# A hybrid streaming-encoder block on eight cores: second chunk's own x loaded early, distance bias built on VectorE, last norm's weights spread by a product, an eighth of a query quarter kept

## Chip, cores and metric

The kernel runs on 8 cores of one Trainium2 chip, one launch, with the same program on every core and different slices of the sequence. The metric is the device time of the slowest core in microseconds (us). Everything is float32. Engines: TensorE (PE) does matrix products, VectorE (DVE) and ScalarE (ACT) work on elements, GpSimd (POOL) issues the expert gathers, SyncE (SP) issues nearly all other transfers, in the order of its program.

## What is computed

One block over 1024 tokens of width 1024, cut to what matters here:

```
h    = rmsnorm(x, g1);  proj = h @ w_in
hg   = HGRN2 recurrence, 4 heads x 128, chunks of 64      # needs all earlier tokens
sw   = windowed attention, 8 heads x 64, own and previous chunk:
       s = q k^T / 8 - slope[head] * |distance|           # the distance bias
       p = softmax with a sink logit per head
x    = x + concat(hg, sw) @ w_out
h2   = rmsnorm(x, g2);  q = h2 @ wq                       # 8 heads x 256
       top 16 of 128x128 key pairs per head and token -> 128 experts per token
x    = x + sum_k gate_k * gelu(h2 . u[idx_k]) * v[idx_k]
out  = rmsnorm(x, final_g)
```

A core owns two chunks of 64 tokens (own chunk 0 and 1) and recomputes the recurrence over the tokens before them.

## The kernel before

The program is written out by hand for each engine: a list of calls (`slot(5)`, `cap(4)`, ...) fixes each engine's order, semaphores tie the engines together. There is no scheduler, so what stands behind a waiting instruction on its engine waits too.

**First part (about 0 to 150 us).** Eight blocks of 128 tokens (`ORDER`) go through the input projection. This part handles blocks 0 to 3, which end with own chunk 0: projections (L1487 "forgets", L1500 "values", L1591/L1592 query and gate, L1608/L1612 window projections), the recurrence, the windowed attention (`window_scores`, `window_probs`), the output projection (L1727), the query products (L1766) and the first top-16 lists.

**Second part (about 150 us to the end).** The experts: 128 slots, 64 for each own chunk. For slot n, `gather(n)` on POOL (L435) fetches one row pair u|v of 8 KB for each of 128 partitions (1 MB), `slot(n)` on DVE (L832) multiplies with the normed rows and sums, ACT does gelu, gate and a diagonal (L1265, L1268, L1271), PE adds the weighted v rows into PSUM (L1809, semaphore `vd`). A partition's two halves hold the two halves of a row's 1024 columns, so a [64 x 1024] tensor lies as [128 x 512]. The buffers form a ring: five up to slot 55, nine from 56 on; a gather waits until its buffer's former slot is done on PE. Between the slots the engines work through blocks 4 to 7 for own chunk 1, whose slots begin at 64.

**SP's list.** `load` is L264, for every transfer into the core. `alibi_in(g)` loads the distance bias of own chunk g, already multiplied by the slopes, [128 x 4 x 128] (256 KB), into `st`; because `st` is also the scratch of the silu, SP waits for `silu` g+1 first. `squares_input` loads x for the row sums of squares, `x_block` the transposed x. `queries_in(k)` loads the quarter `QUARTER[k]` of the query matrix as 8 row slices of [128 x 512]; k = 1 and k = 6 are the same quarter, the first into `gates_mem`, the second into `wzi[:, 0]`. `own_x(g)` loads the core's own x for the residual: `xs[0]` is a tile of its own, `xs[1]` is `rz`, a part of `gates_mem` that is in use until the last block's gates are done, so SP waits for `f` = 8. `last_gain_in` loads the last norm's weights into `gf` (= `ez`, also `gates_mem`), repeated over all tokens by the host, 256 KB.

**Who uses them.** `window_scores(g)` on DVE (L577 to L581) adds the bias to the scores; its first call stands behind `decayed(0, 0)`, its second between slots 6 and 7. `gf` is read when own chunk 0 is finished (L684, before slot 69) and by `second_chunk_finish` (L689). `xs[1]` is added on PE by `x_joined` and read by DVE in `first_x(1)` (L637).

Of the kernel before, what the change touches and what calls it, by code (L numbers as in the profile page):

```python
# [6 lines left out]
P = 128  # L7
# [7 lines left out]
D = 1024  # L15
# [31 lines left out]
LANDED = [16 * BUFFER[:s + 1].count(BUFFER[s]) for s in range(PH * TOPK)]  # L47
QUARTER = [0, 1, 2, 3, 3, 0, 1, 2]
# [13 lines left out]
def shape_constants():  # L62

    t = np.arange(P)
    ident = np.eye(P, dtype=np.float32)
    later = (t[:, None] > t[None, :]).astype(np.float32)
    halves = later * (t[:, None] // T == t[None, :] // T)
    later[0] = 1.0
    pair = (t[:, None] % T == t[None, :] % T).astype(np.float32)
    u = np.arange(T)  # L70
    sums = np.zeros((T, LEVELS + 1, T), np.float32)
    level = np.zeros((T, LEVELS + 1, T), np.float32)
    for n in range(LEVELS):
# [12 lines left out]
    far = np.abs(q + T - j).astype(np.float32)  # L86
    alibi = np.zeros((SW_KV, T, 2, 2, 2 * T), np.float32)
    for g in range(SW_KV):
        for odd in range(2):
            for i in range(2):  # L90
                alibi[g, :, odd, i] = -slopes[g * GROUP + 2 * i + odd] * far
    first = alibi.copy()
    first[..., :T] = -1e30
    alibi, first = (v.reshape(P, GROUP, 2 * T) for v in (alibi, first))
    iota = np.tile(np.arange(TOPK, dtype=np.float32), (P, 1))
    shared = {"c_tables": np.concatenate([ident, pair, later, halves], 1), "c_iota": iota,
              "c_levels": np.concatenate([sums.reshape(T, -1), level.reshape(T, -1)], 1)}
    return shared, np.stack([first, alibi]), np.stack([alibi, alibi])
# [44 lines left out]
def build(nc, a):  # L143
    with ExitStack() as ctx:
# [8 lines left out]
        tables, ones = sb("tables", [P, 4, P]), sb("ones", [P, P])  # L153
# [5 lines left out]
        tiny, unit, undo = sb("tiny", [P, 1]), sb("unit", [P, 1]), sb("undo", [P, 1])  # L159
# [25 lines left out]
        mix_sw = sb("mix_sw", [P, HG, T])  # L185
        qg = sb("qg", [P, HW])
        xs_a = sb("xs", [P, HW])
# [4 lines left out]
        h2_a = sb("h2", [P, D])  # L192
        diag = sb("diag", [P, DIAGS, T])
# [29 lines left out]
        wq_of = [wq_a, wq_b, wq_c, w_gate, w_gate, wq_a, wzi[:, 0], wzi[:, 1]]  # L223
        natural = [wout[:, (k + HG) % BLOCKS, :] for k in range(BLOCKS)]
# [22 lines left out]
        L = {n: sem(n) for n in ("g1_in wz0_in wz1_in wz2_in wz3_in wi0_in wi1_in wi2_in wi3_in lb_in q_in gate_in swq_in swkv_in tables_in levels_in sink_in alibi_in "  # L247
# [6 lines left out]
        S = {n: sem(n) for n in ("lexp lbd lbp lb own own_sb xn ss ms rs ready xg xp z cap ex f logf suf esuf acc kd i vp stp part qg e_silu x_silu silu "  # L254
# [7 lines left out]
        def _(sp):  # L262
# [125 lines left out]
            own_x(0)  # L388
            levels_in()
            alibi_in(0)  # L390
# [9 lines left out]
            queries_in(2, 1, DC)  # L400
            queries_in(3)
            alibi_in(1)
# [6 lines left out]
            own_x(1)  # L409
# [56 lines left out]
        def _(dve):  # L466
# [27 lines left out]
            def constants():  # L494
                v.memset(tiny[:], LOG_FLOOR)
                v.memset(unit[:], LN_SCALE)
                v.memset(undo[:], float(np.log(LN_SCALE)))
                v.memset(ones[:], 1.0)
# [182 lines left out]
            def first_chunk_finish():  # L681
                inverse_norm(2, B_ACC[0])
                dve.wait_ge(L["gf_in"], 16)
# [415 lines left out]
        def _(act):  # L1099
# [157 lines left out]

            def gate_exps(k):
# [177 lines left out]
            peer_scores(5)  # L1436
            slots(65, 67)
# [30 lines left out]
        def _(pe):  # L1468
# [34 lines left out]

            def bounds_spread():
                pe.wait_ge(S["lbd"], 2)
                mm(bank(B_LB), ones[:], lb_diag, start=True, stop=True).then_inc(S["lbp"], 1)
# [45 lines left out]
            def total_decays():  # L1552
# [3 lines left out]
                for h in range(HG):  # L1556
                    done = mm(bank(B_QT[1])[:, h:h + 1], acc[0:1, h * P:(h + 1) * P], ones[0:1, 0:1], start=True, stop=True)
# [193 lines left out]
            def peer_queries(k, lo=0, hi=HC):  # L1751

                if lo == 0:
                    pe.wait_ge(wq_in[{4: 3, 5: 0}.get(k, k)], 32 if k in (1, 2) else 16)
# [6 lines left out]
                for cc in range(lo, hi):  # L1761
                    if k % UNITS == 0 and cc == HC // 2 and lo < cc:
                        pe.wait_ge(S["hT"], 2 * (k // UNITS) + 2)
                    for half in range(2):
                        for par in range(2):
                            done = mm(bank(B_Q)[par * T:(par + 1) * T, 0:2 * P], hT[:, cc, half, :],  # L1766
                                      wq_of[k][:, half * HC + cc, par * 2 * P:(par + 1) * 2 * P],
# [241 lines left out]
            peer_scores(5)  # L2009
            slots(64, 68)  # L2010
# [31 lines left out]
def lay_out(inputs):  # L2042
# [10 lines left out]
    shared, first, alibi = shape_constants()  # L2053
# [12 lines left out]
    shared["gf"] = by_halves(np.broadcast_to(arr("final_norm_g"), (T, D)))[0]  # L2066
# [4 lines left out]
    for c in range(NCORES):  # L2071
# [4 lines left out]
                     "alibi": first if c == 0 else alibi})  # L2076
# [16 lines left out]
```

## Time and profile before

| | |
|---|---|
| three timed runs | 578.14, 578.04, 574.24 us (median 578.04) |
| the profiled execution | 576.95 us, its slowest core's span 574.8 us (core 3) |
| spans of the 8 cores | 565.1 to 574.8 us |
| PE, DVE, ACT, POOL busy on core 3 | 450.4, 340.5, 225.9, 150.5 us |
| moved by DMA on core 3 | 174.67 MB, mean 304 GB/s |

All times below are of core 3, from the start of its span. The profile cuts the span in 40 slices of 14.4 us and gives the busy share of each engine and of the 16 DMA engines in each; the chain is the work that ended last, followed back from the end; a row of the timeline is start, duration, engine, line, operation and, in brackets, how long the engine had idled before it and for what.

### The profile page before, as it was taken

To read this page: it belongs to the slowest core of one execution; us is meant where nothing else is said; L and a number is where in the kernel's file an instruction comes from. 1 tells how busy PE (TensorE), PEld (TensorE's weight loads), DVE (VectorE), ACT (ScalarE), POOL (GpSimd) and SP (SyncE) were. 2 spreads that over 40 slices of the span, in tenths; PEclk is the share of its full clock that TensorE was granted. 3 is DMA by queue.
4 is the path that set the end of the run, shared out by engine and by line. 5 is a ranking of instruction groups with operands and counts; after the bars stand their busy time and mean duration, and the time that the engine had idled before them with its cause. 6 is when DMAs were issued, how large, how long until landed. Compare 5 with 4: busy or idle time off the path is not lost.

```text
span 574.8 us, 5659 instructions; the slowest of 8 cores (565.1 to 574.8 us)
## 1 busy us (share of the span) xinstructions
PE 450.4 (78%) x1808; PEld 169.7 (30%) x1808; DVE 340.5 (59%) x836; ACT 225.9 (39%) x592; POOL 150.5 (26%) x138
## 2 busy tenths in 40 slices
PE   3999999999999879988876885855855656665664
PEld 1443555546533333322233241310211121010111
DVE  2124478526669779868873569386466438634343
ACT  0224443302444855364663333524232432422223
POOL 0010210001333343232332271644243333334300
PEclk9999899998999999998897796866675685556678
DMA  7999644877899899989999999999999999999993
GB/s 216 336 326 328 218 129 146 269 232 242 268 329 333 282 331 340 338 294 333 330 336 341 345 331 327 339 342 339 340 340 324 330 342 347 344 340 331 322 343 137
DMA packets 26636, 174.67 MB, mean 304 GB/s; under 512 B 3760, under 2 KB 3760, under 8 KB 8944
## 3 DMA queue, kind: packets, MB, share of 16 engines
q0 software_dynamic: 18720, 134.23, 69.6%
q1 hardware_dynamic: 7808, 39.97, 21.3%
q8 instruction: 14, 0.23, 0.1%
q14 instruction: 14, 0.11, 0.1%
q10 hardware_dynamic: 80, 0.13, 0.1%
HBM read 173.79 MB, written 0.52 MB: 303 GB/s over the span
## 4 chain that ended last, share of the span: by engine, by line
DMA 42%; PE 32%; DVE 13%; ACT 7%; issue 3%; POOL 1%; SPq 0%; DVEq 0%; ACTq 0%; POOLq 0%
DMA pool<-peer_uv,rows 37%; PE ps L1487 6%; PE ps L1500 6%; DVE pool L832 5%; PE ps L1809 5%; DMA wout<-peer_uv,rows 3%; PE ps L1591 2%; PE ps L1766 2%; PE ps L1727 2%; PE ps L1608 1%; PE ps L1612 1%; ACT L1274 1%; DMA wzi<-w_z 1%; ACT diag L1271 1%; ACT wts L1268 1%
## 5 line engine op out<-in xcount | busy, mean ns | idle before, releaser
L1809 PE MATMUL ps<-pool,diag 128*64 128x512 f32 x384 | 127.7, 748 | 68.5 <-ACT diag L1271 68.3
L435 POOL DMA_INDIRECT pool<-peer_uv,rows x93 | 102.6, 1103 | 209.6 <-PE ps L1809 181.0
L1265 ACT ACTIVATE dots<-dots 128x1 f32<-128x1 f32 x128 | 26.0, 203 | 191.5 <-DVE pool L832 129.4
L832 DVE SCALAR_TENSOR_TENSOR pool<-pool,h 128x1024 f32<-128x1024 f32 x60 | 73.2, 1225 | 37.6 <-DMA pool<-peer_uv,rows 36.4
L1809 PE MATMUL ps<-wout,diag 128*64 128x512 f32 x128 | 55.4, 966 | 37.6 <-ACT diag L1271 37.6
L832 DVE SCALAR_TENSOR_TENSOR pool<-pool,xblk 128x1024 f32<-128x1024 f32 x36 | 44.2, 1229 | 46.6 <-DMA pool<-peer_uv,rows 46.4
L1809 PEld LDWEIGHTS ps<-pool,diag 128*64 128x64 f32 x384 | 22.9, 155 | 150.6 <-ACT diag L1271 135.2
L832 DVE SCALAR_TENSOR_TENSOR wout<-wout,xblk 128x1024 f32<-128x1024 f32 x28 | 34.3, 1225 | 39.5 <-DMA wout<-peer_uv,rows 39.5
L1487 PE MATMUL ps<-wzi,xblk 128*128 128x512 f32 x96 | 48.8, 651 | 10.5 <-DMA wzi<-w_z 9.3
L435 POOL DMA_INDIRECT wout<-peer_uv,rows x32 | 35.2, 1100 | 53.0 <-PE ps L1809 48.0
L1500 PE MATMUL ps<-wzi,xblk 128*128 128x512 f32 x96 | 47.2, 626 | 0.0
L1271 ACT ACTIVATE diag<-tables,wts 128x64 f32<-128x64 f32 x128 | 44.8, 350 | 4.2
L1268 ACT ACTIVATE wts<-gates,dots 128x1 f32<-128x1 f32 x128 | 38.0, 297 | 4.2
L1809 PEld LDWEIGHTS ps<-wout,diag 128*64 128x64 f32 x128 | 9.0, 189 | 79.9 <-ACT diag L1271 79.6
L1487 PEld LDWEIGHTS ps<-wzi,xblk 128*128 128x128 f32 x96 | 18.5, 204 | 36.7 <-issue 36.6
L1500 PEld LDWEIGHTS ps<-wzi,xblk 128*128 128x128 f32 x96 | 17.5, 195 | 25.9 <-issue 24.9
L1274 ACT ACT_TABLE_LOAD x16 | 20.5, 1283 | 0.3
L1265 ACT ACT_TABLE_LOAD x15 | 19.2, 1283 | 0.3
L420 POOL TENSOR_TENSOR wq_a<-wq_a,g1c 128x1024 f32<-128x1024 f32 x2 | 3.8, 1892 | 56.9 <-DMA wq_a<-xT 56.9
L507 DVE SCALAR_TENSOR_TENSOR gates_mem<-gates_mem 128x512 f32<-128x512 f32 x8 | 5.5, 687 | 20.9 <-ACT gates_mem L1118 20.9
L1106 ACT ACTIVATE wout<-wout 128x1024 f32<-128x1024 f32 x8 | 8.4, 1049 | 17.7 <-DMA wout<-x 17.7
L1487 PE MATMUL ps<-wzi,wq_a 128*128 128x512 f32 x32 | 15.2, 615 | 0.0
(283 smaller groups left out, 600.2 us busy)
## 6 DMA issues: line engine op xcount, KB each, us to landing
wout<-x SPq DMA_DIRECT2D x8, 512.0 KB, 14.4
wout<-w_out SPq DMA_DIRECT2D x2, 2048.0 KB, 14.8
wzi<-w_query SPq DMA_DIRECT2D x2, 2048.0 KB
xblk<-xT SPq DMA_DIRECT2D x6, 512.0 KB, 10.2
wzi<-w_z SPq DMA_DIRECT2D x4, 512.0 KB, 9.2
wzi<-w_i SPq DMA_DIRECT2D x4, 512.0 KB, 14.0
pool<-w_q SPq DMA_DIRECT2D x1, 2048.0 KB, 23.0
pool<-w_gate SPq DMA_DIRECT2D x1, 2048.0 KB, 28.1
```

The source lines that it names most:

```text
L435: pool.indirect_dma_start(rings[BUFFER[s]], None, a["peer_uv"], bass.IndirectOffsetOnAxis(ap=at, axis=0)).then_inc(uv_in[BUFFER[s]], 16)
L832: v.scalar_tensor_tensor(u[BUFFER[n]], u[BUFFER[n]], 1.0, h2[g], ALU.mult, ALU.mult, accum_out=dots[:, n:n + 1]).then_inc(S["dot"], 1)
L1265: s.step(f(dots[:, n:n + 1], dots[:, n:n + 1], ACT.Gelu))
L1268: s.step(f(wts[:, n % DIAGS:n % DIAGS + 1], gates[:, k, at:at + 1], ACT.Copy, scale=dots[:, n:n + 1]))
L1271: f(diag[:, n % DIAGS], pair[:, 0:T], ACT.Copy, scale=wts[:, n % DIAGS:n % DIAGS + 1]).then_inc(S["diag"], 1)
L1274: nc.scalar.preload_act_table_set("natural_log_exp_and_others")
L1487: done = mm(bank(B_Z[n]), xb[n][:, c, :], wzi[:, 0, c, :], start=(c == 0), stop=(c == DC - 1))
L1500: done = mm(bank(B_I), xb[n][:, c, :], wzi[:, 1, c, :], start=(c == 0), stop=(c == DC - 1))
L1591: mm(bank(B_PART[g])[0:T], own[:, c, :], w_q[:, c, :], start=(c == 0), stop=(c == DC - 1))
L1727: done = mm(bank(B_Y[g])[half * T:(half + 1) * T], mix[:, c, :], wout[:, part * HG + c, half * HW:(half + 1) * HW], start=(part == 1 and c ...
L1766: done = mm(bank(B_Q)[par * T:(par + 1) * T, 0:2 * P], hT[:, cc, half, :], wq_of[k][:, half * HC + cc, par * 2 * P:(par + 1) * 2 * P], sta ...
L1809: done = mm(bank(B_ACC[g])[half * T:(half + 1) * T], diag[:, n % DIAGS], vr[BUFFER[n]][:, half * HW:(half + 1) * HW], start=(m == 0), stop ...
```

## The change

Four edits.

- **Own x of chunk 1** gets a tile of its own (`xs` is [128 x 2 x 512]); `own_x(1)` stands directly behind `own_x(0)` and waits for nothing.
- **Distance bias.** The host gives the bare distances [128 x 128] (64 KB; 1e33 where a core has no previous chunk) and one slope for each partition and head ([128 x 4], 2 KB). `distances_in(g)` loads them into `far`, a part of `mix_sw`, and no longer waits for the silu; the second load waits for `y` = 1. `window_scores(g)` has one more VectorE operation that writes `far` times slope into `st`.
- **Last norm's weights.** One row of 4 KB is loaded into partition 0. `gain_spread` on PE, behind `peer_scores(5)`, multiplies a row of ones (row 0 of `later`) with its two halves, which puts them on all partitions; `gain_kept` on ACT, behind its `peer_scores(5)`, copies the result to `gf`.
- **One slice kept.** Of the quarter that k = 1 and k = 6 share, row slice 3 stays in `gates_mem` and is read there by k = 6 (`query_weights`); the load for k = 6 leaves it out and is made in two pieces.

To make room, `ones` lies in `h2_a`, and three small constants share a tile.

```diff
+KEPT = 3
-        xs_a = sb("xs", [P, HW])
+        xs_a = sb("xs", [P, 2, HW])
+        slope = sb("slope", [P, GROUP])
+        far = mix_sw[:, 0:2].rearrange("p h t -> p (h t)")
+        def query_weights(k, c):
+            return (wq_b if k == 6 and c == KEPT else wq_of[k])[:, c]
-        xs = [xs_a[:], rz]
+        xs = [xs_a[:, n] for n in range(2)]
-        gf = ez
+        gf, gf_row = ez, gates_mem[0:1, 0:D]
-            def alibi_in(g):
-                sp.wait_ge(S["silu"], g + 1)
-                load(st[:], a["alibi"][g], L["alibi_in"])
+            def distances_in(g):
+                if g > 0:
+                    sp.wait_ge(S["y"], 1)
+                load(far, a["c_far"][g], L["far_in"])
-                load(wq_of[unit][:, lo:hi], a["w_query"][QUARTER[unit]][:, lo:hi], wq_in[unit])
+                for to in (slice(0, KEPT), slice(KEPT + 1, DC)) if unit == 6 else (slice(lo, hi),):
+                    load(wq_of[unit][:, to], a["w_query"][QUARTER[unit]][:, to], wq_in[unit])
             def own_x(g):
-                if g > 0:
-                    sp.wait_ge(S["f"], BLOCKS)
                 load(xs[g], a["x_own"][g], L["xs_in"])
             def last_gain_in():
                 sp.wait_ge(S["f"], BLOCKS)
-                load(gf, a["gf"], L["gf_in"])
+                load(gf_row, a["gf"], L["gf_in"])
...
-                    dve.wait_ge(L["sink_in"], 16)
-                dve.wait_ge(L["alibi_in"], 16 * (g + 1))
+                    dve.wait_ge(L["sink_in"], 32)
+                dve.wait_ge(L["far_in"], 16 * (g + 1))
+                dve.wait_ge(S["silu"], g + 1)
+                s.step(v.tensor_tensor(st[:], far.unsqueeze(1).broadcast_to([P, GROUP, P]), slope[:].unsqueeze(2).broadcast_to([P, GROUP, P]), ALU.mult))
                 dve.wait_ge(S["SC"], g + 1)
...
+            def gain_kept():
+                act.wait_ge(S["gfp"], 1)
+                copy(gf, bank(B_XT[1])).then_inc(S["gf"], 1)
...
+            def gain_spread():
+                pe.wait_ge(L["gf_in"], 16)
+                pe.wait_ge(S["hT"], 4)
+                for half in range(2):
+                    done = mm(bank(B_XT[1])[half * T:(half + 1) * T], later[0:1, 0:T], gf_row[:, half * HW:(half + 1) * HW], start=True, stop=True)
+                done.then_inc(S["gfp"], 1)
```

SP's transfers between the first piece of `w_out` and its second, before (names are tile<-input; `wout<-x` are the inputs of the squares):

```order
L264 DMA wout<-w_out 128x4096
L264 DMA xs<-x_own 128x512
L264 DMA levels<-c_levels 64x896
L264 DMA st<-alibi 128x512
L264 DMA wout<-x 128x1024
L264 DMA xblk<-xT 128x1024
L264 DMA wout<-x 128x1024
L264 DMA wout<-w_out 128x4096
```

The same place of SP's list in the changed kernel:

```order
L274 DMA wout<-w_out 128x4096
L274 DMA xs<-x_own 128x512 x2
L274 DMA levels<-c_levels 64x896
L274 DMA mix_sw<-c_far 128x128
L274 DMA slope<-c_slope 128x4
L274 DMA wout<-x 128x1024
L274 DMA xblk<-xT 128x1024
L274 DMA wout<-x 128x1024
L274 DMA wout<-w_out 128x4096
```

One [128 x 512] transfer more stands ahead of `levels`, and the small distances with the slopes stand where the bias stood.

SP's last loads before:

```order
L264 DMA local_mem<-w_query 128x3584
L264 DMA pool<-w_query 128x4096
L264 DMA st<-alibi 128x512
L264 DMA local_mem<-subkeysT 128x512
L264 DMA xblk<-xT 128x1024 x2
L264 DMA wzi<-w_query 128x4096 x2
L264 DMA gates_mem<-gf 128x512
L264 DMA gates_mem<-x_own 128x512
```

And in the changed kernel:

```order
L274 DMA local_mem<-w_query 128x3584
L274 DMA mix_sw<-c_far 128x128
L274 DMA pool<-w_query 128x4096
L274 DMA local_mem<-subkeysT 128x512
L274 DMA xblk<-xT 128x1024 x2
L274 DMA wzi<-w_query 128x1536
L274 DMA wzi<-w_query 128x2048
L274 DMA wzi<-w_query 128x4096
L274 DMA gates_mem<-gf 1x1024
```

The second load for the bias moved ahead of the pool's query weights, the load for k = 6 is two pieces with 3584 of its 4096 columns, `gf` is one partition, and the own x is gone from the end.

DVE around `window_scores(1)`, before (L832 is a slot's product, L577 to L581 the scores):

```order
L832 SCALAR_TENSOR_TENSOR pool,dots<-pool,h2 128x1024
L577 SCALAR_TENSOR_TENSOR st<-ps,st 128x512
L578 TENSOR_REDUCE ssum<-st 128x4
L579 TENSOR_TENSOR ssum<-ssum,sink 128x4
L580 TENSOR_TENSOR esink<-sink,ssum 128x4
L581 TENSOR_TENSOR st<-st,ssum 128x512
L832 SCALAR_TENSOR_TENSOR pool,dots<-pool,h2 128x1024
```

And in the changed kernel:

```order
L845 SCALAR_TENSOR_TENSOR pool,dots<-pool,h2 128x1024
L586 TENSOR_TENSOR st<-mix_sw,slope 128x512
L590 SCALAR_TENSOR_TENSOR st<-ps,st 128x512
L591 TENSOR_REDUCE ssum<-st 128x4
L592 TENSOR_TENSOR ssum<-ssum,sink 128x4
L593 TENSOR_TENSOR esink<-sink,ssum 128x4
L594 TENSOR_TENSOR st<-st,ssum 128x512
```

One operation of [128 x 512] is added between slot 6 and the scores; the first call, behind `decayed(0, 0)`, gets the same one.

## Rows read from the trace of the kernel before

**Rows 1.** The page's 40 slices: busy tenths of PE and DMA, and GB/s.

```profile
PE   3999999999999879988876885855855656665664
DMA  7999644877899899989999999999999999999993
GB/s 216 336 326 328 218 129 146 269 232 242 268 329 333 282 331 340 338 294 333 330 336 341 345 331 327 339 342 339 340 340 324 330 342 347 344 340 331 322 343 137
```

**Rows 2.** The page: the chain that ended last, by engine.

```profile
DMA 42%; PE 32%; DVE 13%; ACT 7%; issue 3%; POOL 1%; SPq 0%; DVEq 0%; ACTq 0%; POOLq 0%
```

**Rows 3.** Windows: busy us (instructions) by engine, PEclk, DMA share, GB/s.

```profile
75.00:145.00 70.00, 69.88 (x422) 38.93 (x422) 41.41 (x117) 20.61 (x50) 4.17 (x4) 0.96 0.66 207
145.00:150.00 5.00, 4.80 (x55) 3.41 (x51) 4.47 (x16) 1.73 (x5) 2.64 (x3) 1.00 0.69 214
172.00:193.00 21.00, 18.88 (x84) 7.57 (x84) 20.15 (x44) 10.99 (x30) 7.89 (x7) 1.00 0.92 304
250.00:255.00 5.00, 4.61 (x14) 1.35 (x14) 4.86 (x18) 1.70 (x6) 2.72 (x2) 1.00 0.66 213
260.00:560.00 300.00, 204.85 (x728) 58.82 (x726) 178.78 (x440) 113.80 (x336) 102.00 (x94) 0.71 0.99 336
```

**Rows 4.** Timeline of SP's issues: start, us, transfer.

```profile
49.35 0.61 SPq L264 DMA_DIRECT2D xs<-x_own  x1
72.06 0.33 SPq L264 DMA_DIRECT2D st<-alibi  x1
125.98 0.33 SPq L264 DMA_DIRECT2D pool<-w_query  x1
141.71 0.33 SPq L264 DMA_DIRECT2D st<-alibi  x1
255.01 45.27 SPq L264 DMA_DIRECT2D wzi<-w_query  x2
300.32 0.44 SPq L264 DMA_DIRECT2D gates_mem<-gf  x1
300.81 0.52 SPq L264 DMA_DIRECT2D gates_mem<-x_own  x1
```

**Rows 5.** The page's queues (packets, MB, share) and issues (KB, us to landing).

```profile
q1 hardware_dynamic: 7808, 39.97, 21.3%
...
gates_mem<-gf SPq DMA_DIRECT2D x1, 256.0 KB, 17.6
...
levels<-c_levels SPq DMA_DIRECT2D x1, 224.0 KB, 20.5
```

**Rows 6.** Timeline of PE: its first need of `levels`, and the first level scores.

```profile
78.31 0.64 PE L1673 MATMUL ps<-levels,gates_mem 64*128 64x448 f32 x1
86.52 0.91 PE L1683 MATMUL ps<-local_mem 128*64 128x64 f32 x12
```

**Rows 7.** Timeline of DVE around the first and the second `window_scores`.

```profile
84.51 0.68 DVE L581 TENSOR_TENSOR st<-st,ssum 128x512 f32<-128x512 f32 x1
87.65 0.63 DVE L610 TENSOR_TENSOR local_mem<-ps,levels 64x448 f32<-64x448 f32 x1 [1.79 <-PE ps L1684]
92.22 0.69 DVE L588 TENSOR_TENSOR st<-st,ssum 128x512 f32<-128x512 f32 x1
172.09 1.23 DVE L832 SCALAR_TENSOR_TENSOR pool<-pool,h 128x1024 f32<-128x1024 f32 x1 [1.07 <-DMA pool<-peer_uv,rows]
```

**Rows 8.** Timelines of PE and ACT where the spread and its copy go.

```profile
372.70 1.08 PE L1809 MATMUL ps<-pool,diag 128*64 128x512 f32 x4 [1.27 <-ACT diag L1271]
...
102.62 0.59 ACT L1186 COPY swT<-ps 128x512 f32<-128x512 f32 x1 [2.16 <-PE ps L1648]
374.91 0.20 ACT L1265 ACTIVATE dots<-dots 128x1 f32<-128x1 f32 x1 [1.89 <-DVE wout L832]
```

**Rows 9.** Timeline of POOL: two gathers' issues.

```profile
163.10 0.94 POOL L435 DMA_INDIRECT pool<-peer_uv,rows  x1 [3.97 <-PE ps L1809]
164.31 1.90 POOL L435 DMA_INDIRECT pool<-peer_uv,rows  x1 [0.27 <-issue]
```

More of the change, by code:

```diff
@@ L86, in shape_constants @@
     far = np.abs(q + T - j).astype(np.float32)
-    alibi = np.zeros((SW_KV, T, 2, 2, 2 * T), np.float32)
+    slope = np.zeros((SW_KV, T, 2, 2), np.float32)
     for g in range(SW_KV):
@@ L90, in shape_constants @@
             for i in range(2):
[L91 to L94, printed above, removed]
+                slope[g, :, odd, i] = -slopes[g * GROUP + 2 * i + odd]
+    far = np.concatenate([far, far], 0)
+    first = far.copy()
+    first[:, :T] = 1e33
     iota = np.tile(np.arange(TOPK, dtype=np.float32), (P, 1))
     shared = {"c_tables": np.concatenate([ident, pair, later, halves], 1), "c_iota": iota,
+              "c_slope": np.ascontiguousarray(slope.reshape(P, GROUP)),
               "c_levels": np.concatenate([sums.reshape(T, -1), level.reshape(T, -1)], 1)}
-    return shared, np.stack([first, alibi]), np.stack([alibi, alibi])
+    return shared, np.stack([first, far]), np.stack([far, far])
 class Steps:
@@ L151, in build @@
         ps = ctx.enter_context(nc.psum_tensor("ps", [P, 8, 512], F32))
-        tables, ones = sb("tables", [P, 4, P]), sb("ones", [P, P])
+        tables = sb("tables", [P, 4, P])
         ident, pair, later, halves = (tables[:, n] for n in range(4))
@@ L158, in build @@
         iota = sb("iota", [P, TOPK])
-        tiny, unit, undo = sb("tiny", [P, 1]), sb("unit", [P, 1]), sb("undo", [P, 1])
+        fixed = sb("fixed", [P, 3])
+        tiny, unit, undo = (fixed[:, n:n + 1] for n in range(3))
         sink, esink = sb("sink", [P, GROUP]), sb("esink", [P, GROUP])
@@ L192, in build @@
         h2_a = sb("h2", [P, D])
+        ones = h2_a[:, 0:P]
         diag = sb("diag", [P, DIAGS, T])
@@ L245, in build @@
         OWN = slice(T, P)
-        L = {n: sem(n) for n in ("g1_in wz0_in wz1_in wz2_in wz3_in wi0_in wi1_in wi2_in wi3_in lb_in q_in gate_in swq_in swkv_in tables_in levels_in sink_in alibi_in "
+        L = {n: sem(n) for n in ("g1_in wz0_in wz1_in wz2_in wz3_in wi0_in wi1_in wi2_in wi3_in lb_in q_in gate_in swq_in swkv_in tables_in levels_in sink_in far_in "
                                  "wsw_in whg_in g2_in xs_in gf_in iota_in sk_in sk3_in out_sem").split()}
@@ L253, in build @@
         v_in = [sem(f"v_in{n}") for n in range(2)]
-        S = {n: sem(n) for n in ("lexp lbd lbp lb own own_sb xn ss ms rs ready xg xp z cap ex f logf suf esuf acc kd i vp stp part qg e_silu x_silu silu "
+        S = {n: sem(n) for n in ("gfp gf lexp lbd lbp lb own own_sb xn ss ms rs ready xg xp z cap ex f logf suf esuf acc kd i vp stp part qg e_silu x_silu silu "
                                  "swq swkv kv_sb QT qT KT kT TR swT SC s p pn PT pT OT mixsw carry Dp E QK hs at kdv state bt bt_sb "
@@ L388, in _ @@
             own_x(0)
+            own_x(1)
             levels_in()
-            alibi_in(0)
+            distances_in(0)
+            gains_in(slope[:], "c_slope", "sink_in")
             squares_input(5)
@@ L400, in _ @@
             queries_in(2, 1, DC)
+            distances_in(1)
             queries_in(3)
-            alibi_in(1)
             keys_in(12, 16, "sk3_in")
@@ L497, in constants @@
                 v.memset(undo[:], float(np.log(LN_SCALE)))
-                v.memset(ones[:], 1.0)
+                v.memset(ones, 1.0)
             def keys_and_forget(n, step):
@@ L682, in first_chunk_finish @@
                 inverse_norm(2, B_ACC[0])
-                dve.wait_ge(L["gf_in"], 16)
+                dve.wait_ge(S["gf"], 1)
                 v.scalar_tensor_tensor(xs[0], xs[0], xstat[:, 1, 2:3], gf, ALU.mult, ALU.mult).then_inc(S["fin"], 1)
@@ L1436, in _ @@
             peer_scores(5)
+            gain_kept()
             slots(65, 67)
@@ L1556, in total_decays @@
                 for h in range(HG):
-                    done = mm(bank(B_QT[1])[:, h:h + 1], acc[0:1, h * P:(h + 1) * P], ones[0:1, 0:1], start=True, stop=True)
+                    done = mm(bank(B_QT[1])[:, h:h + 1], acc[0:1, h * P:(h + 1) * P], ident[0:1, 0:1], start=True, stop=True)
                 done.then_inc(S["bt"], 1)
@@ L1753, in peer_queries @@
                 if lo == 0:
-                    pe.wait_ge(wq_in[{4: 3, 5: 0}.get(k, k)], 32 if k in (1, 2) else 16)
+                    pe.wait_ge(wq_in[{4: 3, 5: 0}.get(k, k)], 32 if k in (1, 2, 6) else 16)
                     if k > 0:
@@ L1766, in peer_queries @@
                             done = mm(bank(B_Q)[par * T:(par + 1) * T, 0:2 * P], hT[:, cc, half, :],
[L1767 removed]
+                                      query_weights(k, half * HC + cc)[:, par * 2 * P:(par + 1) * 2 * P],
                                       start=(cc == 0 and half == 0), stop=(cc == HC - 1 and half == 1))
@@ L2009, in _ @@
             peer_scores(5)
+            gain_spread()
             slots(64, 68)
@@ L2051, in by_halves @@
         return np.ascontiguousarray(v.reshape(-1, T, 2, HW).transpose(0, 2, 1, 3).reshape(-1, P, HW))
-    shared, first, alibi = shape_constants()
+    shared, first, far = shape_constants()
     w_in, wq = arr("w_in")[0], arr("peer_wq")[0]
@@ L2065, in lay_out @@
     shared["lb_logits"] = np.ascontiguousarray(arr("hg_lb_logits").reshape(2, HG, P).transpose(2, 0, 1).reshape(P, 2 * HG))
-    shared["gf"] = by_halves(np.broadcast_to(arr("final_norm_g"), (T, D)))[0]
+    shared["gf"] = arr("final_norm_g").reshape(1, D)
     shared["peer_uv"] = np.concatenate([arr("peer_u")[0], arr("peer_v")[0]], 1)
@@ L2075, in lay_out @@
         maps.append({**shared, "x": mine, "xT": turned, "x_own": by_halves(own),
-                     "alibi": first if c == 0 else alibi})
+                     "c_far": first if c == 0 else far})
     return maps
```

3 lines of the change are left out of this document (1 added, 2 removed).

## The prediction

> **What bounds the kernel now.** I read three views in this order: the 40 slices, the chain of work that ended last, and the windows around the places of the change. In the slices the reader is to see two regimes [rows 1]. For the first ten slices, some 145 us, PE stands at 9 tenths but for the very first, and DMA falls to 4 in between. From slice 19 on (about 259 us) DMA stands at 9 in every slice but the last, at 322 to 347 GB/s, while PE falls to 5 and 6. The chain gives 42% to DMA and 32% to PE [rows 2]. The windows sharpen this: between 75 and 145 us PE is busy 69.88 of 70.00 us and DMA 0.66; between 260 and 560 us DMA is busy 0.99 at 336 GB/s, PE only 205 of 300 us [rows 3]. Between them lies a mixed stretch: DMA mostly full, but with holes, 0.69 at 145 to 150 and 0.66 at 250 to 255, and a piece from 172 to 193 us in which VectorE works 20.15 of 21 us [rows 3].
>
> So a byte taken away after about 255 us shortens the time by its share of the DMA stream. A byte taken away before 150 us brings nothing as long as PE never waits for it, and work added to an engine costs only where that engine releases PE (before 150) or the ring of gathers without cover.
>
> **Part 1: bytes out of the full stretch (the term that counts).** The query loads for k = 6 and k = 7 are issued at 255.01 and, after the 45 us wait that row shows, at 300.3, gf at 300.32 and the second own x at 300.81 [rows 4]. All of it moves while DMA is at 0.99. Removed there: one slice of [128 x 512] floats, 262,144 bytes; own x, 262,144 bytes; gf, 262,144 less the 4,096 that remain. Together 786,432 - 4,096 = 782,336 bytes. At 336 GB/s [rows 3] that is 2.33 us. A second way: the queue of SP's loads took 21.3% of 574.8 us = 122.4 us for 39.97 MB [rows 5], 3.06 us for a MB, so 0.782 MB are 2.40 us. I take 2.4. What is late next does not change: the stream of gathers ends about 2.4 us sooner, and the tail behind it is untouched. The query load in two pieces costs SP one issue more, 0.33 to 0.61 us by the rows of single issues [rows 4], with the gf load behind it; nothing is in a hurry there, since gf is first read in the changed kernel near 372 us [rows 8].
>
> **Part 2: bytes moved into or out of the first 150 us.** The second bias was issued at 141.71 [rows 4]; it loses 192 KB, 0.6 us at 336 GB/s. But the five us from 145 to 150 have a hole of 0.31 of their time, 1.6 us, in DMA [rows 3], so the bytes lie ahead of a hole and I count 0; the upper bound is 0.6. The first bias loses its wait: it held SP until 72.06 [rows 4]. The loads behind it (x for squares, then x of block 5) come sooner, and PE, full without a gap, does not wait for them. The second load's new wait, for `y`, stands ahead of the query quarter issued at 125.98, which waited for the end of `part` 2 [rows 4]; in PE's program the products of `y` are made ahead of the last of `part` 2, so the older wait still ends last and the subkeys and x blocks queued behind on SP do not move. The own x now goes ahead of `levels`: 256 KB at the 336 GB/s of the full stretch are 0.8 us. `levels` was issued right behind the own x (49.35 + 0.61 = 49.96 [rows 4]) and landed 20.5 us later [rows 5], at about 70.5; PE needs it at 78.31 [rows 6]. If the squares' input that now follows at once (512 KB) and the distances (64 KB) share its time too, it is 832 KB or 2.5 us: landing at 73.0, still 5 us early. Cost 0. Without that cover each us late is a us on PE.
>
> **Part 3: one VectorE operation, twice.** The new product reads and writes [128 x 512] with spread operands; the nearest row is L588, 0.69 us [rows 7], with the step between two such operations 0.72. First call: it pushes the end of the scores' last operation from 84.51 + 0.68 = 85.19 to 85.91. PE's level scores, which wait for it, began at 86.52 [rows 6], and VectorE then idled 1.79 us ahead of L610 [rows 7]. Covered, with 0.6 us to spare on PE's side; cost 0, and 0.1 or 0.2 us if the wait for it adds to the step. Second call, between slots 6 and 7: VectorE idled 1.07 us for the gather ahead of slot 7 at 172.09 [rows 7], and 0.72 fits into that. Cost 0. It matters, because slot 7 opens the stretch in which VectorE has no gap, and its end sets the next gathers. If the cover were gone, 0.72 us on the ring.
>
> **A page's rule against this part.** One gather took 0.94 us to issue and the next, while VectorE was busy, 1.90 [rows 9]. The Trainium skill, page "SBUF — State Buffer", section "SBUF: two separate sides", warns that some VectorE operations lock the port that GpSimd needs to write a gather's descriptors. By that rule the second call could hold one issue for the difference of the two rows, 0.96 us, and the sum would be 1.4 instead of 2.4 if that lay on the path. By the rows it does not: the issue wait of one gather lies behind several that are still in flight, so I keep 0.
>
> **Part 4: the spread of gf.** On PE two products of [64 x 512], like the two of a slot, which take 1.08 us [rows 8], ahead of slot 64; PE idled 1.27 us there for ScalarE [rows 8]. On ScalarE one copy of [128 x 512], 0.59 us by L1186, ahead of slot 65, where it idled 1.89 us for VectorE [rows 8]. Both covered, and besides behind a ring of nine buffers in a stretch bound by DMA (DMA 0.99 [rows 3]); cost 0. `gain_spread` waits for the gf row: before, the 256 KB landed 17.6 us after the issue at 300.32 [rows 4, 5], so by 318, over 50 us before slot 64 at 372.70 [rows 8].
>
> **The sum.** 2.4 us less on the profiled execution's own 576.95 us (span 574.8): 574.6 us. That execution lies 1.1 us under the median of the timed runs, 578.04. The middle of all four executions is between 576.95 and 578.04, 577.5, and I forecast from there: 575.1 us.
>
> **Rivals.**
>
> - *More comes back.* The second bias counts after all, 0.6 us, and less traffic fills a hole; 3.0 us, 574.5. For it: 140 to 145 is near the first gathers. Against: VectorE's gapless piece from 172 and the hole at 250 to 255 [rows 3] lie behind it and swallow what was won before.
> - *The bytes were free.* The ring of gathers, not DMA, sets the cadence, and its slots end when they ended: 577.5. For it: POOL's rows say that each gather waited for PE's slot [rows 9]. Against: DMA at 0.99 for 300 us [rows 3]; POOL waits because the ring is full, not because PE is slow, as PE itself idles for ScalarE, and that for VectorE, and that for a gather [rows 7, 8].
> - *VectorE's cover fails* at slot 7: 0.72 us of the 2.4 go, 575.8.
> - *Slower: `levels` late.* The place is PE at 78.31. The squares' input, the distances and the second own x share the DMA engines with it. The price is one us for each us after 78.31; from a landing at 80.7 on, 10.2 us later than now, the kernel is slower than before. At 6 us after PE's need, 577.5 + 6 - 2.4 = 581.1. Against it: the extra bytes, 832 KB, are worth 2.5 us, not 10.2.
>
> **How the numbers follow.** The forecast of 2.4 us: 0.70. More comes back: 0.08. Cover fails: 0.08. Bytes free: 0.10. Slower: 0.04. The forecast's own range is 1.7 to 3.0 us off. The executions before lie between 574.24 and 578.14, so a median can be some 2 us off either way without any cause in the change; that and the cases from 3.0 us to 0 give 572.0 to 578.5. Only a difference of over 1%, 5.8 us, can be told from no change here. Faster by over 1% would need more than twice the sum: 0.05, out of the case in which more comes back and the spread between executions. Slower by over 1%: 0.03, out of the last case. Within 1%: 0.92.
>
> **What would show it.** Right: DMA still at 0.99 between 260 and 550 us at about 336 GB/s, about 173.5 MB moved (174.67 less 0.78 and less twice 0.197 for the biases), slots 64 and later some 2.4 us sooner against slot 50, the first slot at the same time as before; `levels` never named as what ended a wait; no wait of PE for gf. Part 3 is wrong if slot 7 starts over 0.3 us later than its gather landed. Wrong altogether: a new gap of PE before 150 us, or DMA below 0.97 after 260 us.

## The result, and the profile after

| | before | changed |
|---|---|---|
| median of 21 runs each | 576.72 us | 574.73 us |
| ratio, 95% interval | | 0.9961, 0.9945 to 0.9976 |
| profiled execution, spans of the cores | 565.1 to 574.8 us | 564.6 to 573.3 us |
| moved by DMA | 174.67 MB | 173.76 MB |

The ratio is 2.2 us less (1.4 to 3.2) on 576.72. The forecast was 575.1 us, 2.4 us less. Ratios leave disturbed executions out, in which some cores show a lower granted clock and the time is some per cent longer, so here and below they are not always those of the medians.

The 40 slices of the changed kernel (its slowest core, core 2), which answer to [rows 1], and below them its chain, which answers to [rows 2]:

```profile
PE   4999999999998889987776885655756766665674
DMA  8999823986899999999999999999999999999993
GB/s 231 326 334 328 274 87 134 306 269 205 302 279 338 288 309 343 336 314 309 326 340 348 340 297 334 340 346 338 341 316 340 335 338 339 349 334 333 338 322 116
...
DMA 39%; PE 38%; DVE 13%; ACT 6%; issue 2%; POOL 1%; SPq 0%; DVEq 0%; POOLq 0%; ACTq 0%
```

The two regimes are the same: PE full in the first part, DMA at 9 tenths to the end in the second. SP's queue of loads (packets, MB, share) and the windows of core 3 (columns as in [rows 3]):

```profile
q1 hardware_dynamic: 7954, 39.06, 20.8%
```

```profile
145.00:150.00 5.00, 5.00 (x35) 2.98 (x32) 3.52 (x10) 2.32 (x5) 0.96 (x2) 0.81 0.94 297
260.00:560.00 300.00, 205.77 (x752) 59.01 (x750) 178.40 (x434) 111.75 (x338) 99.07 (x93) 0.72 0.99 335
```

The columns from the end are PEclk, DMA share and GB/s. DMA is still at 0.99 between 260 and 560 us, and PE was busy without a gap from 75 to 145 us as before (69.84 of 70.00 us on this core). Its queue of loads carries 0.91 MB less, 39.97 to 39.06. SP's issues on core 3 of the changed kernel, which answer to [rows 4]:

```profile
48.91 1.07 SPq L274 DMA_DIRECT2D xs<-x_own  x2
50.02 1.67 SPq L274 DMA_DIRECT2D levels<-c_levels  x1
...
71.61 0.33 SPq L274 DMA_DIRECT2D xblk<-xT  x1
...
121.96 0.33 SPq L274 DMA_DIRECT2D mix_sw<-c_far  x1
125.27 0.33 SPq L274 DMA_DIRECT2D pool<-w_query  x1
...
250.84 45.65 SPq L274 DMA_DIRECT2D wzi<-w_query  x3
296.53 0.45 SPq L274 DMA_DIRECT2D gates_mem<-gf  x1
```

The wait for the silu is gone, the second distances go out at 121.96 and hold up nothing, and behind `gf` nothing follows. The added work, on core 2: the product's second call on VectorE, and the spread on PE with its copy on ScalarE.

```profile
163.69 1.23 DVE L845 SCALAR_TENSOR_TENSOR pool<-pool,h 128x1024 f32<-128x1024 f32 x1 [2.07 <-DMA pool<-peer_uv,rows]
...
164.84 0.69 DVE L586 TENSOR_TENSOR st<-mix_sw,slope 128x512 f32<-128x512 f32 x1
...
167.28 0.68 DVE L594 TENSOR_TENSOR st<-st,ssum 128x512 f32<-128x512 f32 x1
167.97 1.23 DVE L845 SCALAR_TENSOR_TENSOR pool<-pool,h 128x1024 f32<-128x1024 f32 x1
```

```profile
368.26 1.07 PE L1527 MATMUL ps<-gates_mem,tables 1*64 1x512 f32 x4
370.02 1.08 PE L1835 MATMUL ps<-pool,diag 128*64 128x512 f32 x4 [0.69 <-ACT diag L1288]
```

```profile
370.23 0.57 ACT L1273 COPY gates_mem<-ps 128x512 f32<-128x512 f32 x1
372.09 0.20 ACT L1282 ACTIVATE dots<-dots 128x1 f32<-128x1 f32 x1 [1.28 <-DVE wout L845]
```

Durations are as priced: 0.69, 1.07 and 0.57 us. PE and ScalarE still idle behind them. VectorE does not: in [rows 7] slot 7 (172.09) waited 1.07 us for its gather; here it starts with no wait right behind the scores, and the idle time lies ahead of slot 6.

### The profile page after: what moved, and what is told of

It is laid out like the page before. It is cut to its first block, busy times and chain, and to the rows that moved or that the text cites. A ratio compares the mean times of both kernels' runs of the same rounds, so it can differ in the third digit from the quotient of the medians.

```text
span 573.3 us, 5675 instructions; the slowest of 8 cores (564.6 to 573.3 us)
## 1 busy us (share of the span) xinstructions
PE 450.2 (79%) x1812; PEld 168.6 (29%) x1812; DVE 340.4 (59%) x838; ACT 225.1 (39%) x593; POOL 153.4 (27%) x138
## 2 busy tenths in 40 slices
DMA packets 26782, 173.76 MB, mean 303 GB/s; under 512 B 3905, under 2 KB 4161, under 8 KB 9090
## 3 DMA queue, kind: packets, MB, share of 16 engines
q1 hardware_dynamic: 7954, 39.06, 20.8%
## 4 chain that ended last, share of the span: by engine, by line
DMA 39%; PE 38%; DVE 13%; ACT 6%; issue 2%; POOL 1%; SPq 0%; DVEq 0%; POOLq 0%; ACTq 0%
DMA pool<-peer_uv,rows 35%; PE ps L1505 8%; PE ps L1518 7%; PE ps L1835 6%; DVE pool L845 5%; DMA wout<-peer_uv,rows 4%; PE ps L1617 2%; PE ps L1753 2%; PE ps L1792 2%; PE ps L1638 1%; PE ps L1634 1%; ACT L1291 1%; ACT diag L1288 1%; DMA wzi<-w_z 1%; ACT wts L1285 1%
## 5 line engine op out<-in xcount | busy, mean ns | idle before, releaser
L446 POOL DMA_INDIRECT pool<-peer_uv,rows x93 | 105.5, 1134 | 209.4 <-PE ps L1835 183.4
L1505 PE MATMUL ps<-wzi,xblk 128*128 128x512 f32 x96 | 49.3, 657 | 7.8 <-DMA wzi<-w_z 7.8
L1518 PE MATMUL ps<-wzi,xblk 128*128 128x512 f32 x96 | 49.8, 655 | 0.0
L446 POOL DMA_INDIRECT pool<-peer_uv,lead_row x1 | 1.2, 1162 | 56.1 <-DVE lead_row L764 56.1
```

Source lines behind the costliest of these rows:

```text
L446: pool.indirect_dma_start(rings[BUFFER[s]], None, a["peer_uv"], bass.IndirectOffsetOnAxis(ap=at, axis=0)).then_inc(uv_in[BUFFER[s]], 16)
L1505: done = mm(bank(B_Z[n]), xb[n][:, c, :], wzi[:, 0, c, :], start=(c == 0), stop=(c == DC - 1))
L1518: done = mm(bank(B_I), xb[n][:, c, :], wzi[:, 1, c, :], start=(c == 0), stop=(c == DC - 1))
```

## The experiments

The runs fall into three sessions, each on one chip and with its own runs of the kernel before (medians 571.98, 572.76 and 579.4 us). Differences in us are the ratio's distance from 1 times that median. Where a run is set against "the change's ratio", that is the 0.9961 of the result, from another session: in the second session the changed kernel itself was not timed, and in the third it came to 0.9931 (0.9884 to 0.9978).

**Each half alone.** The bias edit put into the kernel before:

```diff
-            alibi_in(0)
+            distances_in(0)
+            gains_in(slope[:], "c_slope", "sink_in")
...
+            distances_in(1)
             queries_in(3)
-            alibi_in(1)
```

> The kernel before with the distance bias edit alone (64 KB of distances, slopes, one more VectorE product per call, no wait for the silu). Theory (only bytes in the full DMA stretch count): 0 us against before, at most -0.6 if the second bias counted after all. Rival (the gain comes from the early part, from SP's wait for the silu that is gone): -2.2 us. Rival (the added VectorE product costs): +0.7 us.

Measured: ratio 0.9992 (0.9968 to 1.0016), -0.5 us (-1.8 to +0.9).

And the changed kernel with that edit undone, so that the own x, `gf` and the kept slice are left:

```diff
-            distances_in(0)
-            gains_in(slope[:], "c_slope", "sink_in")
+            alibi_in(0)
...
-            distances_in(1)
             queries_in(3)
+            alibi_in(1)
```

> The changed kernel with the distance bias edit undone: own x early, last norm's weights as one row, one query slice kept. Theory (bytes in the full stretch, 0.782 MB at 3.0 us for a MB): -2.3 us against before, the same as the whole change. Rival (the early part gives the gain): 0 us.

Measured: 0.9961 (0.9937 to 0.9984), -2.2 us (-3.6 to -0.9), the same ratio as the whole change. The bias edit alone shows nothing beyond its interval, and the -2.2 us of the rival that the early part gives the gain lies outside it. The added product does not show as 0.7 us either, but that is within the interval. What the change brings comes with the three edits that take bytes out after 250 us; these three were not separated from each other.

**More bytes, late and early.** 3.15 MB more behind `gf`:

```diff
             last_gain_in()
+            for n in range(6):
+                if n:
+                    sp.wait_ge(L["more_in"], 16 * n)
+                load(xb[6], a["xT"][n], L["more_in"])
             first_chunk_out()
```

> The changed kernel with 6 x 512 KB more (3.15 MB) loaded by SP behind the last norm's weights, about 297 us, one after another, into an input block that is dead by then; nobody waits for them. Theory: 3.0 us for each MB, +9.4 us on the changed kernel, +7.1 us against before. Rival (the ring of gathers and not DMA sets the pace): as the changed kernel, -2.3 us against before.

Measured: 1.0115 (1.0091 to 1.0139), +6.6 us (+5.2 to +8.0); from the -2.2 of the change that is 8.8 us for 3.15 MB, 2.8 us a MB (with both intervals, about 2.3 to 3.3). DMA was as full as before (core 2):

```profile
260.00:560.00 300.00, 206.41 (x721) 58.86 (x722) 172.29 (x423) 108.88 (x325) 101.08 (x93) 0.68 0.99 338
```

And 2.62 MB more at about 72 us, ahead of the second piece of `w_out`:

```diff
+            sp.wait_ge(S["lbp"], 1)
+            for n in range(2):
+                if n:
+                    sp.wait_ge(L["more_in"], 32)
+                load(h2_a[:].rearrange("p (c t) -> p c t", c=DC), a["xT"][n], L["more_in"])
+                load(local_mem[:, 0:1536].rearrange("p (c t) -> p c t", c=3), a["w_query"][n][:, 0:3], L["more_in"])
             output_weights_in(0)
...
+            sp.wait_ge(L["more_in"], 64)
             keys_in(0, 12, "sk_in")
```

(In both runs the small early load of `iota` shares a semaphore with the slopes, which frees one for the added loads.)

> The changed kernel with 2.62 MB more loaded by SP at about 72 us, ahead of the second piece of w_out, into places that are not used yet; the next loads wait for them. Theory: they fall into the stretch where DMA is a third busy and PE is the bound, so 0 us on the changed kernel, -2.3 us against before; at most +1 if w_out comes late for its product. Rival (every byte counts alike): +7.9 us on the changed kernel, +5.6 against before.

Measured: 0.9991 (0.9958 to 1.0023), -0.5 us (-2.4 to +1.3). That is 1.7 us over the change's ratio; the expected -2.3 is just inside the interval, and the +5.6 us of bytes that count alike everywhere are far outside. PE stayed full with DMA at 0.72 (core 4), where the changed kernel has 0.63 on the same core:

```profile
75.00:145.00 70.00, 69.84 (x456) 39.10 (x456) 46.14 (x132) 23.95 (x60) 5.31 (x6) 1.00 0.72 247
```

**Fewer bytes.** The load for k = 6 left out, so that k = 6 computes with what lies in the buffer (the gathers are as many, but fetch other rows):

```diff
-            queries_in(6)
             queries_in(7)
...
+                    if k != 6:
```

> The changed kernel without the load of the query weights for k = 6 (7 slices, 1.835 MB), so that k = 6 computes with what lies in the buffer; all instructions of the engines are the same. Theory (3.0 us for each MB in the full stretch): -5.5 us on the changed kernel, -7.8 us against before. Rival (the ring of gathers sets the pace once some bytes are gone, so less comes back): between -2.3 and -5 us against before.

Measured: 0.9941 (0.9900 to 0.9981), -3.4 us (-5.7 to -1.1). The theory's -7.8 is outside, the rival's range holds it. The windows of its core 0, its slowest, show where a part of the rest went:

```profile
270.00:280.00 10.00, 9.95 (x32) 3.88 (x33) 8.09 (x23) 5.62 (x15) 3.29 (x4) 0.83 0.69 242
...
260.00:540.00 280.00, 192.99 (x685) 57.10 (x682) 167.19 (x415) 105.31 (x314) 99.41 (x92) 0.68 0.97 330
```

With the load gone there is a hole of 0.31 in ten microseconds, 3.1 us, at 270 to 280, and the whole stretch falls from 0.99 to 0.97. The other cores read 0.53 to 0.92 in these ten microseconds, all eight cores of the changed kernel 0.98 to 1.00. POOL waits for PE's slots there:

```profile
271.42 0.94 POOL L445 DMA_INDIRECT pool<-peer_uv,rows  x1 [3.42 <-PE ps L1835]
276.00 1.20 POOL L445 DMA_INDIRECT pool<-peer_uv,rows  x1 [3.65 <-PE ps L1835]
```

These waits are nothing new (the changed kernel has one of 3.80 us at 275.85 on core 2); new is that nothing else is in flight meanwhile. While the ring has five buffers, the gathers alone do not fill DMA here; SP's loads did. So about 3 us a MB holds for adding, and for taking away only as long as something else fills the queue. The 2.2 us of the change's 0.78 MB (1.8 to 4.1 us a MB by its interval) agree with that price and are too few to fix it.

**The covers.** The product four times in the second call, in the first call (there with `g == 0`), and the spread twelve times:

```diff
+                for _ in range(4 if g == 1 else 1):
                     s.step(v.tensor_tensor(st[:], far.unsqueeze(1).broadcast_to([P, GROUP, P]), slope[:].unsqueeze(2).broadcast_to([P, GROUP, P]), ALU.mult))
...
-                for half in range(2):
+                for half in (0, 1) * 12:
```

> The changed kernel with the VectorE product of the bias made four times in the second call of window_scores (3 x 0.72 = 2.2 us more between slots 6 and 7). My prediction's cover there (1.07 us of idle time, 0.72 used) is then gone: 2.2 - 0.35 = 1.8 us more if the stretch behind it sets the gathers, -0.5 us against before. Rival (the ring of gathers has slack enough, DMA is full behind it and what is lost comes back): 0 on the changed kernel, -2.3 us against before.

Measured: 0.9998 (0.9974 to 1.0022), -0.1 us (-1.5 to +1.3), as expected of a cover that is used up; at the change's ratio, 0.9961, it would be below the interval. The four took 2.87 us and slot 7 started with no wait behind them (core 3, as in the changed kernel above):

```profile
162.11 2.87 DVE L587 TENSOR_TENSOR st<-mix_sw,slope 128x512 f32<-128x512 f32 x4
167.33 1.22 DVE L846 SCALAR_TENSOR_TENSOR pool<-pool,h 128x1024 f32<-128x1024 f32 x1
```

DMA shows the loss without any ratio. Between 150 and 200 us its share is 0.92 to 0.97 on the eight cores of this run, and 0.97 to 0.99 on those of the two other cover runs; on average that is 2 us of 50. Core 3 of this run and of the one with the product in the first call:

```profile
150.00:200.00 50.00, 43.01 (x186) 16.35 (x182) 41.49 (x95) 29.39 (x69) 17.56 (x15) 1.00 0.93 306
150.00:200.00 50.00, 43.96 (x191) 16.64 (x187) 40.77 (x94) 30.41 (x72) 17.90 (x15) 1.00 0.99 323
```

> The changed kernel with the product made four times in the first call (2.2 us more ahead of the first scores, in the part that PE bounds). PE's level scores wait for the end of these scores with 0.6 us to spare by my prediction: +1.5 us on the changed kernel, -0.8 us against before. Rival (PE has other work ahead and absorbs it): 0 on the changed kernel, -2.3 us against before.

Measured: 1.0024 (0.9983 to 1.0066), +1.4 us (-1.0 to +3.8). The expected -0.8 lies inside, nothing finer can be said of the time. The trace shows the mechanism: on all eight cores PE's level scores wait for the end of the window scores, 1.44 to 1.63 us, where three products of 0.73 us less 0.6 us to spare make 1.6. On core 6:

```profile
77.53 4.56 DVE L587 TENSOR_TENSOR st<-mix_sw,slope 128x512 f32<-128x512 f32 x4
```

```profile
84.68 0.88 PE L1710 MATMUL ps<-local_mem 128*64 128x64 f32 x12 [1.57 <-DVE st L595]
```

> The changed kernel with the product that spreads the last norm's weights made twelve times (11 x 1.07 = 11.8 us more on PE ahead of slot 64). Theory (nine buffers of 3.1 us each lie between a gather's issue and its use, DMA stays full): 0 on the changed kernel, -2.3 us against before. Rival (PE's time at slot 64 is on the path): up to +11.8 us, +9.5 against before.

Measured: 0.9997 (0.9973 to 1.0020), -0.2 us (-1.5 to +1.1): 2 us over the change's ratio. My theory's -2.3 is outside, and so is the rival's +9.5. PE, POOL and a window on core 5, its slowest:

```profile
364.23 18.36 PE L1527 MATMUL ps<-gates_mem,tables 1*64 1x512 f32 x48
```

```profile
384.79 0.93 POOL L446 DMA_INDIRECT pool<-peer_uv,rows  x1 [19.28 <-PE ps L1835]
```

```profile
364.00:383.00 19.00, 19.00 (x56) 5.31 (x54) 10.25 (x33) 0.84 (x2) 1.24 (x2) 0.57 0.99 355
380.00:390.00 10.00, 9.79 (x30) 2.37 (x26) 0.80 (x5) 4.15 (x15) 3.58 (x4) 0.64 0.73 257
```

The twelve took 18.36 us, not 12.8, because the granted clock fell to 0.57 during them. POOL then issued nothing for 19.28 us; DMA lived on what was in flight up to about 380 us, and then had a hole of 0.27 in ten microseconds, 2.7 us. Core 7 has a hole too (0.92 between 360 and 400 us, like core 5); on the other six DMA stayed at 0.99, with spreads of 15.8 to 18.2 us. So the ring of nine covers some 16 to 18 us of PE and not 19, and the 1.07 us of the real spread lie well inside. That the two holes make up the 2 us of the ratio is not shown.

**`levels`.** The traces of the second session showed something that I had priced at 0. The first need of `levels` by PE, in the run with the fourfold product of the second call (core 3), and what VectorE and POOL did just after:

```profile
74.79 0.64 PE L1700 MATMUL ps<-levels,gates_mem 64*128 64x448 f32 x1 [1.81 <-DMA levels<-c_levels]
```

```profile
77.56 2.38 DVE L587 TENSOR_TENSOR st<-mix_sw,slope 128x512 f32<-128x512 f32 x1
```

```profile
77.32 2.07 POOL L431 TENSOR_TENSOR xblk<-xblk,g1c 128x1024 f32<-128x1024 f32 x1 [11.08 <-DMA xblk<-xT]
```

PE waited for `levels`. In the profile of the changed kernel itself no core did, nor did one in that of before. But in all the runs of the first two sessions with the second own x ahead of `levels` some of the eight cores did, by 0.18 to 2.65 us. In the bias edit alone, where it is not ahead, none did. The third session tests the order of SP's loads, with the changed kernel beside it.

> The changed kernel, unchanged, as the measure for the three beside it on the same chip: -2.2 us against before.

Measured: 0.9931 (0.9884 to 0.9978), -4.0 us (-6.7 to -1.3). Five of the eight cores waited for `levels`, 0.15 to 0.73 us.

```diff
-            output_weights_in(1)
-            own_x(0)
-            own_x(1)
             levels_in()
             distances_in(0)
             gains_in(slope[:], "c_slope", "sink_in")
+            output_weights_in(1)
+            own_x(0)
...
             gains_in(hgnc[:], "hgn", "g2_in")
+            own_x(1)
```

> The changed kernel with SP's order mended: levels, distances and slopes ahead of the first piece of w_out, the second own x behind the second piece of w_out (about 86 us, DMA a third busy). Theory now: in the earlier runs PE waited up to 2.65 us for levels on some cores, about 0.5 to 1 us on a mean core that decides; without the wait -0.5 to -1.5 us on the changed kernel, -2.7 to -3.7 against before. Rival (the wait is absorbed by later slack): 0 on the changed kernel.

Measured: 0.9911 (0.9877 to 0.9945), -5.2 us (-7.1 to -3.2). No core waited for `levels` any more (core 7, its slowest):

```profile
43.40 0.57 SPq L274 DMA_DIRECT2D levels<-c_levels  x1
```

```profile
76.27 0.64 PE L1699 MATMUL ps<-levels,gates_mem 64*128 64x448 f32 x1
```

It is faster than the kernel before; against the changed kernel the 1.2 us between the two are less than either interval. The wait is shown to be gone, what it was worth is not shown.

```diff
-            levels_in()
             distances_in(0)
...
             x_block(5)
+            levels_in()
```

> The changed kernel with levels loaded later, behind the x of block 5 (issued at about 72 us instead of 50). If a us of PE's waiting there costs a us: levels lands at about 80, PE needs it at 72 to 78, so +4 us on the changed kernel, +1.8 against before. Rival (PE has slack later on): 0 on the changed kernel.

Measured: 1.0061 (1.0025 to 1.0098), +3.5 us (+1.4 to +5.7), 7.5 us over the changed kernel in the same session (with both intervals, about 4 to 11). The expected +1.8 is inside the interval, the rival's 0 on the changed kernel is not. On core 0, PE's wait and, 12.6 us behind it, the first level scores; on core 4, with the same wait, they come 8.3 us behind:

```profile
76.48 1.11 PE L1699 MATMUL ps<-levels,gates_mem 64*128 64x448 f32 x1 [3.04 <-DMA levels<-c_levels]
89.06 0.91 PE L1709 MATMUL ps<-local_mem 128*64 128x64 f32 x12
...
77.66 0.64 PE L1699 MATMUL ps<-levels,gates_mem 64*128 64x448 f32 x1 [3.15 <-DMA levels<-c_levels]
85.94 0.91 PE L1709 MATMUL ps<-local_mem 128*64 128x64 f32 x12
```

The 4.3 us between them are the clock. PE had idled for the 3.04 us of the wait, and behind it the clock was granted at the lower level, 1.2 GHz, for most of ten microseconds; on core 4 it stayed at the upper one. Core 0 and core 4 between 76 and 86 us:

```profile
76.00:86.00 10.00, 9.52 (x40) 6.08 (x41) 4.11 (x10) 2.06 (x4) 1.85 (x1) 0.51 0.02 9
76.00:86.00 10.00, 8.34 (x47) 4.60 (x48) 4.88 (x11) 4.25 (x8) 1.89 (x1) 1.00 0.06 21
```

Core 1, with a wait of 3.34 us, went as core 0 (13.1 us to the level scores), core 5, with 2.67 us, as core 4. The other four cores of this execution ran at a lower clock throughout and did not wait. So lateness here costs the wait, 3 us, and on some cores 4 to 5 us of lower clock on top, together about the 7.5 us between the two ratios. That is read from one execution; when the clock falls is not shown: a wait of 2.46 us was followed by it on core 5 of the run with the bias edit undone, one of 2.65 us on core 3 of the run with the early bytes was not.

The kernel before with the same order:

```diff
+            levels_in()
             output_weights_in(1)
             own_x(0)
-            levels_in()
```

> The kernel before with levels ahead of the first piece of w_out and nothing else. In the trace of before PE did not wait for levels on any core: 0 us. Rival (levels was late before too): -0.5 to -1.5 us.

Measured: 1.0011 (0.9971 to 1.0051), +0.6 us (-1.7 to +3.0). No gain shows, and no core waited for `levels` in the kernel before or in this one: its lateness came with the second own x ahead of it.

## Why the prediction came out, and which steps did not

**What bounds the kernel, and part 1: right.** The stretch after 250 us is bound by DMA, and 0.78 MB out of it gave 2.2 us, by the whole change and by its byte edits alone; I had 2.4. The later dose gives 2.8 us a MB where I had 3.0. "The bytes were free" is refuted by the dose. One reading was loose: from slice 19 on PE's row has 5 to 8, not 5 and 6 [rows 1]. That the two sizes agree within 0.2 us is luck, as the intervals are over a us wide.

**Part 2: the biases not contradicted, `levels` wrong in its reach.** The second bias was counted as nothing for the sake of a hole in DMA from 145 to 150 us. That hole was core 3's: on cores 0, 1 and 5 of the same execution DMA was at 0.99 to 1.02 there. The interval of the bias edit alone holds 0 and -0.6 alike. The step that failed reads "still 5 us early. Cost 0." It took PE's need from core 3 of one execution, 78.31, and the landing as 73.0. On core 1 of the same execution `levels` was issued at 45.52 and landed 25.7 us later, at 71.2, and PE needed it at 73.97: 2.8 us early, of which the 2.5 us that I had priced myself leave 0.3. In later runs it came up to 2.65 us late on single cores. It was the mechanism of my slower rival, at 0.04, small instead of large: it does not make the kernel slower, it takes a part of the gain, at most 2.65 us on a core and in the profiled run of the change nothing. Its price, "one us for each us", was too low where the clock fell behind the wait. The kernel before's own trace held the warning, two cores further:

```profile
45.52 0.57 SPq L264 DMA_DIRECT2D levels<-c_levels  x1
levels<-c_levels SPq DMA_DIRECT2D x1, 224.0 KB, 25.7
73.97 0.64 PE L1673 MATMUL ps<-levels,gates_mem 64*128 64x448 f32 x1
```

The clock had its part in the margin too. In the profiled executions of both kernels all eight cores had a lowered clock between 60 and 75 us, and PE reached `levels` late. In the bias edit alone the clock was full there on all eight, and PE needed `levels` at 72.24 to 74.42. Core 3 of the kernel before and of the bias edit alone:

```profile
60.00:75.00 15.00, 15.00 (x66) 9.01 (x63) 8.67 (x15) 6.00 (x11) 3.08 (x2) 0.85 0.57 192
60.00:75.00 15.00, 14.55 (x63) 8.95 (x62) 10.74 (x16) 6.07 (x11) 4.77 (x3) 1.00 0.83 267
```

**Part 3: the duration right, the covers half right.** 0.69 us it is. In the first call PE did not wait, and began to when three more were added, as the spare time of 0.6 us said. Part of the operation even hides behind a wait for the score products (0.47 us ahead of L590 on core 2 of the changed kernel). In the second call the cover of 1.07 us was not the kernel's but that of cores 3 and 4: on the other six cores of the execution before, slot 7 had waited for 0.17 us (core 0) or not at all. In the changed kernel slot 7 waited on cores 0 and 6 alone, by 0.18 and 0.26 us, and the idle time lay mostly ahead of slot 6. So on most cores the product had nothing there to hide behind, and my 0 is not shown. That 2.2 us more left 2 us of holes in DMA says the same. My mark for it, a slot 7 starting over 0.3 us after its gather landed, cannot be read off the rows. The 0.7 us themselves are below what was measured (-0.5 us, -1.8 to +0.9, for the bias edit).

**The page's rule.** I set the port lock aside for the gathers, and nothing in the gathers spoke against that: with the product made four times, three cores issued a gather during it, in 0.94, 0.99 and 1.38 us. It came up at another place: the first call's product took 2.38 us instead of 0.68 on cores where POOL's scaling of block 5 had begun just before it (by 0.07 us or more), in none to seven of the eight, by the run. The Trainium skill, page "SBUF — State Buffer", section "SBUF: two separate sides", says that a VectorE operation with two SBUF inputs and a GpSimd operation that reads SBUF exclude each other, and the whole instruction waits. The rows agree: 77.56 + 2.38 = 79.94, 0.55 us after POOL's end at 79.39. I had not asked what the new operation would meet. The meeting itself is older than the change; in the kernel before it fell on another operation, on core 3 on this one, which takes 0.55 us elsewhere:

```profile
80.14 2.27 DVE L601 TENSOR_TENSOR local_mem<-local_mem 128x384 f32<-128x384 f32 x1
80.10 1.90 POOL L420 TENSOR_TENSOR xblk<-xblk,g1c 128x1024 f32<-128x1024 f32 x1 [15.46 <-DMA xblk<-xT]
```

So the 0.6 us to spare that I read on core 3 already had such a meeting inside. Nor did it cost PE anything where the product was hit: with seven of eight hit, in the changed kernel of the third session, the level scores began without a wait on all eight cores.

**Part 4: right.** 1.07 us on PE, 0.57 on ScalarE, both with idle time left behind them. What I said of the cover's depth in the expectations, nine buffers of 3.1 us, was too much.

**Marks.** DMA at 0.99 held. "About 173.5 MB moved" did not: it was 173.76, because I counted the own x as taken out of the total, and it is only moved to an earlier place; 0.26 MB of the kept slice, 0.26 of `gf` and 0.39 of the biases make the 0.91 MB. "Slots 64 and later some 2.4 us sooner against slot 50" did not show: from slot 50 to slot 64 the cores took 41.4 to 44.6 us before (mean 43.6) and 41.7 to 45.1 us after (mean 42.7). The mark was badly set, since slot 50 starts after 316 us and the bytes left out had moved by about 318. No core waited for `gf`, but `levels` did come to be named as what ended a wait. That the first slot stays where it was can't be judged by one execution each: on core 3 it began 2.7 us sooner, on core 1 4.1 us later.

## What to carry to other kernels

Where one resource is full for half the time, price every edit by what it takes from that stretch, in bytes times the measured us a MB, and look in the rest only for waits that it may open; the price for taking away ends where the next limit lets holes appear, so look how much is in flight without the load you remove. Read a margin on the core and in the execution where it is smallest, at full clock too, and not on the slowest core: a load that is put ahead of another eats the margin of the fastest core first. A wait of TensorE can cost more than itself, by the clock that is granted behind it. When an operation is added, ask what it meets on the other engines.

## What the runs showed of the hardware that I had not expected

- A VectorE product of [128 x 512] took 2.38 us instead of 0.68 when a GpSimd tensor operation of [128 x 1024] had begun just before it (2.07 us instead of 1.90 for that one). On three cores where the two began within 0.02 us of each other, it was GpSimd's that grew, to 2.45 and 2.46 us, and VectorE's took its 0.68.
- Behind a wait of about 3 us TensorE's clock was granted at the lower level for most of 10 us on two cores (0.51 over 10 us), and two others kept the full clock after waits of 2.67 and 3.15 us.
- A product with one row of weights, [1 x 64] by [1 x 512] twice, costs PE the same 1.07 us as a slot's two with 128 rows (1.08).
- Twelve of them one after another ran into a lower granted clock (0.57 over 19 us, between the two levels 1.2 and 2.4 GHz), and took 18.36 us.
